# The expert layers of a streaming encoder trunk, written out pass by pass or as loops whose closing branch is hinted

## The chip, the cores and the metric

The kernel runs on one core of one Trainium2 chip. The metric is the device time of one execution in microseconds (us). The kernel before takes 1444.48 us, the median of 3 runs (1442.94 to 1446.16).

## The reference

Two layers run over 576 tokens, 512 of a prompt and 64 of a running stream. Layer 0 mixes tokens by RG-LRU and HGRN2 heads, layer 1 by an S5 state-space layer. After each mixer comes a mixture of experts, and after each of these four parts a LayerNorm. The change touches the mixture of experts alone:

```
probs = softmax(xt @ router_w + router_b)          # 16 experts in 4 groups of 4
# the best group, the top 2 experts in it, their normalised gates: combine (tokens, 16)
for e in range(16):
    h = silu(xt @ w_gate[e]) * (xt @ w_up[e])      # 1024 -> 512, twice
    y = y + combine[:, e:e+1] * (h @ w_down[e])    # 512 -> 1024
```

Everything is in float32. Each expert has three weight matrices of 2 MB.

## The kernel before

The router sorts the tokens by expert into blocks of 96 rows in HBM (`xg`), one block per expert. The expert stage takes the 16 blocks one after the other; its outputs go to `yg` and are gathered afterwards. Were a block too small, further rounds would run in a loop behind an `If`; with these inputs they don't run.

One expert is one pass. All five engines have their own program for it, and semaphores alone order them; there is no scheduler, the code is written out by hand and Python loops unroll it.

- SyncE (`experts_sp`) starts the three weight loads of an expert, each when its buffer is free: gate weights into `raw0`, up weights into `raw1`, down weights in turn into `raw2` and `raw3` (`down_home`). All loads of this queue follow one another.
- ScalarE (`experts_act`) copies each matrix to a rounded `whi` (`hi`), copies the transposed tokens (`xt_hi`), applies `silu`, and takes out the results (`ht_hi_`, `y_ev`).
- VectorE (`experts_dve`) forms the rest `wlo = raw - whi` (`lo`), whose end frees the buffer for the next load, and the same for tokens and hidden rows (`xt_lo`, `ht_lo_`), and multiplies the two halves (`h`).
- TensorE (`experts_pe`) multiplies in three parts (`mm3`: whi by the low tokens, wlo by the high, whi by the high). A pass is `up(0, it)`, the transposes `ht(it-1)`, `up(1, it)`, the transposes `xt(it+1)`, `down(it-1)`: 72 matmuls of 512 columns and 12 transposes. `up(0, it)` opens with waits for `silu`, `xtl` (the low tokens, line 744) and `lo0` (the low gate weights).
- GpSimd (`experts_pool`) loads the next token block and stores the finished one.

All the waits name a constant count. In each program the first and the last passes differ from the others.

Of the kernel before, what the change touches and what calls it, by code (L numbers as in the profile page):

```python
# [39 lines left out]
E = 16  # L40
# [19 lines left out]
def stream_kernel(nc, a, o):  # L60

    with ExitStack() as ctx:
# [14 lines left out]
        def sem(name):  # L77
            return ctx.enter_context(nc.semaphore(name))
# [62 lines left out]
        def l0(name, cols, low=False):  # L141
            cols = cols if isinstance(cols, list) else [cols]
            n = 4
            for c in cols:
                n *= c
            n = -(-n // 32) * 32
            where = l0b_at if low else l0_at
            t = at(name, [P] + cols, where[0])
            where[0] += n
            assert where[0] <= (TEMP_AT if low else SB_END), name  # L150
            return t
# [8 lines left out]
        ld = l0("ld", LRU_U)  # L160
# [74 lines left out]
        def s(name):  # L235
            if name not in S:
                S[name] = sem(name)
            return S[name]
# [14 lines left out]
        landed = {}  # L253
# [295 lines left out]
        def step_count(eng, l):  # L549
            eng.wait_ge(s("routed"), l + 1)  # L550
            return eng.value_load(nstep[0:1, 0:1], min_val=E, max_val=E * ROUNDS_MAX)
# [3 lines left out]
        xe_banks = ps[:, 4:6, :].rearrange("p a (k t) -> p a k t", t=P)[:, :, :, 0:CAP]  # L555
        h_bank = ps[:, 6, :].rearrange("p (k t) -> p k t", t=P)[:, :, 0:CAP]

        def down_home(e):

            return 2 + e % 2 if isinstance(e, int) else 2  # L560

        def experts_sp(sp_, l):
            L = f"_{l}"
            w3 = [a["moe_w_gate"][l].rearrange("e (p k) n -> p e k n", p=P),
                  a["moe_w_up"][l].rearrange("e (p k) n -> p e k n", p=P),
                  a["moe_w_down"][l].rearrange("e (p k) n -> p e k n", p=P)]

            def fetch(home, q, e):

                src = w3[q][:, e:e + 1] if isinstance(e, int) else w3[q][:, bass.ds(e, 1)]  # L570
                src = src.rearrange("p e k n -> p (e k) n")
                sp_.dma_start(raw[home][:].rearrange("p (k n) -> p k n", k=src.shape[1]), src
                              ).then_inc(s(f"ld{home}" + L), 16)

            def up_weights(q, e):
                sp_.wait_ge(s(f"lo{q}" + L), e)
                fetch(q, q, e)

            def down_weights(e):
                if e >= 2:  # L580
                    sp_.wait_ge(s("lo2" + L), e - 1)
                fetch(down_home(e), 2, e)

            for q in range(2):
                sp_.wait_ge(s("lo_done"), (9 + q, 20 + 2 * q)[l])
                fetch(q, q, 0)
            sp_.wait_ge(*mixed[l])
            down_weights(0)
            down_weights(1)
            up_weights(0, 1)  # L590
            up_weights(1, 1)
            down_weights(2)
            for e in range(2, E):
                if e >= 4:
                    down_weights(e - 1)
                up_weights(0, e)
                up_weights(1, e)
            down_weights(E - 1)
            steps = step_count(sp_, l)
            with sp_.If(steps > E):  # L600
                with sp_.Fori(E, steps) as it:
                    for q in range(3):
                        sp_.wait_ge(s(f"lo{q}" + L), it + extra[q])
                        fetch(q, q, it % E)

                sp_.wait_ge(*((s("rounds_over"), 1), (s("comb"), NT + 1))[l])

        def experts_pool(pool, l):
            L = f"_{l}"

            def load_x(it):
                pool.wait_ge(s("p_xt" + L), it)
                rows = xg[bass.ds(it * CAP, CAP)] if not isinstance(it, int) else xg[it * CAP:it * CAP + CAP]
                pool.dma_start(xe[0:CAP, :], rows).then_inc(s("xe" + L), 16)

            def store_y(it):
                pool.wait_ge(s("y_ev" + L), it + 1)
                rows = yg[bass.ds((it + 1) * CAP - CAP, CAP)] if not isinstance(it, int) else yg[it * CAP:it * CAP + CAP]
                pool.dma_start(rows, ysb[0:CAP, :]).then_inc(s("y_st" + L), 16)

            load_x(2)
            for it in range(2, E - 1):
                load_x(it + 1)
                store_y(it - 2)
            for it in range(E - 3, E - 1):
                store_y(it)
            pool.wait_ge(s("p_xt" + L), E)
            ln_gains_pool(pool, f"ffn{l}")
            store_y(E - 1)
            steps = step_count(pool, l)  # L630
            with pool.If(steps > E):
                with pool.Fori(E, steps) as it:
                    load_x(it)
                    store_y(it)
                    pool.wait_ge(s("y_st" + L), it * 16 + 16)

        def experts_act(act, l, early=None):
            L, sa = f"_{l}", nc.scalar

            def hi(q, it, done, landed=16):  # L640
                home = down_home(it) if q == 2 else q
                act.wait_ge(s(f"ld{home}" + L), 16 * (it // 2) + 16 if q == 2 and isinstance(it, int) else it * 16 + landed)
                if not (isinstance(it, int) and it == 0):
                    act.wait_ge(s(done + L), it)
                sa.activation(whi[q][:], raw[home][:], ACT.Copy).then_inc(s(f"hi{q}" + L), 1)  # L645
# [24 lines left out]
                sa.activation(ysb[0:CAP, :].rearrange("p (a c) -> p a c", a=2), ps[0:CAP, 2:4, :],  # L670
                              ACT.Copy).then_inc(s("y_ev" + L), 1)

            def step(it, prev=True, prev2=True, nxt=True, down=True):
                if prev and down:
                    hi(2, it - 1, "p_d")
                if prev2:
                    y_ev(it - 2)
                if prev:
                    ht_hi_(it - 1)
                silu(it)  # L680
                if not prev:
                    xe_copy(1, 1)
                if nxt:
                    hi(0, it + 1, "p_g")
                    xt_hi(it + 1)
                    hi(1, it + 1, "p_u")
# [3 lines left out]
            def xe_copy(e, half):  # L690
                act.wait_ge(s("ranked"), 5 * l + 2 + 2 * e + half)
                sa.activation(xe[0:CAP, 512 * half:512 * half + 512], ps[0:CAP, 2 + half, :], ACT.Copy).then_inc(s("r_exp"), 1)
# [8 lines left out]
            for tiles, n in ((slice(0, NT - 1), TT), (slice(NT - 1, NT), TILES[-1][1])):  # L701
                x = xtok[0:n, tiles, :]
                sa.activation(x, x, ACT.Copy, scale=ALPHA).then_inc(s("x_alpha"), 1)
            for it in range(2, E - 1):
                step(it)
            step(E - 1, nxt=False)
            last = down_home(E - 1)
            act.wait_ge(s(f"ld{last}" + L), 16 * (E // 2))
# [25 lines left out]
        def experts_dve(dve, l, early=None):  # L734
            L, v = f"_{l}", nc.vector

            def lo(q, it, done=0):
                dve.wait_ge(s(f"hi{q}" + L), it + (1 + done))
                home = down_home(it) if q == 2 else q
                v.tensor_tensor(wlo[q][:], raw[home][:], whi[q][:].bitcast(F32), ALU.subtract).then_inc(s(f"lo{q}" + L), 1)  # L740

            def xt_lo(it):
# [10 lines left out]
                dve.wait_ge(s("hth" + L), it + 1)  # L753
                v.tensor_tensor(ht_lo[:, :, 0:CAP], h_bank, ht_hi[:, :, 0:CAP].bitcast(F32), ALU.subtract).then_inc(s("htl" + L), 1)

            def step(it, prev=True, nxt=True, down=True):
                if prev and down:
                    lo(2, it - 1)
                if prev:
                    ht_lo_(it - 1)  # L760
                if nxt:
                    lo(0, it + 1)
                    h(it)
                    xt_lo(it + 1)
                    lo(1, it + 1)
# [3 lines left out]
            xt_lo(0)  # L769
            step(0, prev=False)  # L770
            step(1, down=False)
            for it in range(2, E - 1):
                step(it)
            step(E - 1, nxt=False)
            last = down_home(E - 1)
            for h_ in range(2):
# [22 lines left out]
        def experts_pe(pe, mm3, l):  # L799
            L, te = f"_{l}", nc.tensor  # L800
# [17 lines left out]
                rows_product(1, 0)  # L818

            def xt(it):  # L820
                if isinstance(it, int) and it == 1:
                    pe.wait_ge(s("r_exp"), 5 * l + 5)
                else:
                    pe.wait_ge(s("xe" + L), it * 16 - 16)
                pe.wait_ge(s("xtl" + L), it)
                x_turned()
# [42 lines left out]
            def step(it, prev=True, nxt=True):  # L869
                up(0, it, "p_g")  # L870
                if not prev:
                    rows_product(1, 1)
                if prev:
                    ht(it - 1)
                up(1, it, "p_u")
                if nxt:
                    xt(it + 1)
                if prev:
                    down(it - 1)

            xt_first()
            step(0, prev=False)
            for it in range(1, E - 1):
                step(it)
            up(0, E - 1, "p_g")
            ht(E - 2)
# [168 lines left out]
        def pre(name):  # L1055
# [3 lines left out]
        q = {n: pre(n) for n in ("are", "aim", "x", "y", "t", "e", "ex", "r", "k", "sn", "sh", "cm", "co", "nr", "den",  # L1059
                                 "ar", "ai", "fr", "fi", "w1", "w2", "sre", "sim")}  # L1060
# [1562 lines left out]
```

## Time and profile before

| | |
|---|---|
| median of 3 runs | 1444.48 us |
| the profiled execution, its time | 1440.31 us |
| its span (first to last instruction) | 1438.6 us |
| TensorE busy | 1248.0 us (87%) |
| VectorE busy | 996.1 us (69%) |
| ScalarE busy | 713.4 us (50%) |
| mean granted TensorE clock | 0.924 of full |

The page cuts the span into 40 equal slices of 36 us; the two expert stages are the two long runs in which the DMA digits stand at 8 and 9. PE is TensorE's matmuls, PEld its weight loads, DVE is VectorE, ACT ScalarE, POOL GpSimd, SP SyncE. An engine's sequencer reads the program and hands instructions to the engine's queue; a row with a q behind the engine's name is one of the sequencer. DMA queues of the kind "instruction" carry the program itself.

### The profile page before, as it was taken

What the parts mean: (1) busy time and instruction counts of PE and PEld (TensorE: products, weight loads), DVE (VectorE), ACT (ScalarE), POOL (GpSimd) and SP (SyncE); (2) the same over time, 40 slices, a digit from 0 to 9 for tenths busy, and PEclk for the clock granted to TensorE, in tenths of its full rate; (3) what the DMA queues carried; (4) which work ended last, traced back from release to release, by engine and by line L of the source; (5) the groups of instructions that cost most, each with busy time, mean ns of one, the idle gap of its engine ahead of it and who ended that gap; (6) DMA issues with size and microseconds to landing.
All of it is one profiled execution on the core that took longest, in us unless ns stands there. A gap on an engine that the chain in (4) does not pass through costs nothing. (4 is left out here: it accounts for less than half of the span.)

```text
span 1438.6 us, 16520 instructions
## 1 busy us (share of the span) xinstructions
PE 1248.0 (87%) x6833; PEld 962.8 (67%) x6833; DVE 996.1 (69%) x1061; ACT 713.4 (50%) x640; POOL 126.7 (9%) x189
## 2 busy tenths in 40 slices
PE   6899999798989999999296744899988999999974
PEld 5898888586466776777174634877854776777751
DVE  5885655535668887887788996442465678888857
ACT  4652323202367777776231734631353767777750
POOL 2000000000400000000300020000004000000012
PEclk9999999598999999999598786999989999999997
DMA  9532010153689999997736035351046899999937
GB/s 260 224 89 75 24 63 6 36 182 118 239 296 361 384 383 384 387 390 288 199 56 105 2 38 31 136 189 43 17 176 247 301 392 382 388 391 388 392 122 197
DMA packets 78950, 301.33 MB, mean 209 GB/s; under 512 B 22964, under 2 KB 40752, under 8 KB 66512
## 3 DMA queue, kind: packets, MB, share of 16 engines
q1 hardware_dynamic: 63128, 246.07, 49.1%
q0 software_dynamic: 15744, 54.18, 11.9%
q8 instruction: 55, 0.90, 0.3%
q14 instruction: 23, 0.19, 0.0%
HBM read 264.23 MB, written 33.64 MB: 207 GB/s over the span
## 5 line engine op out<-in xcount | busy, mean ns | idle before, releaser
L740 DVE TENSOR_TENSOR wlo<-raw,whi 128x4096 fp32r<-128x4096 f32 x92 | 404.6, 4422 | 125.5 <-ACT whi L645 124.6
L645 ACT ACTIVATE whi<-raw 128x4096 fp32r<-128x4096 f32 x92 | 332.8, 3627 | 67.9 <-DMA raw<-in_moe_w_gate 35.3
L2440 PE MATMUL ps<-whi,xet_lo 128*96 128x512 f32 x528 | 212.7, 403 | 13.3 <-issue 12.8
L2442 PE MATMUL ps<-whi,xet_hi 128*96 128x512 f32 x528 | 208.6, 395 | 0.0
L2441 PE MATMUL ps<-wlo,xet_hi 128*96 128x512 f32 x528 | 208.3, 394 | 0.0
L2440 PEld LDWEIGHTS ps<-whi,xet_lo 128*96 128x96 f32 x528 | 87.0, 165 | 56.3 <-issue 23.5
L2440 PE MATMUL ps<-ft_hi,wlo 128*128 128x288 f32 x384 | 120.5, 314 | 3.1 <-DVE wlo L2185 3.1
L2441 PE MATMUL ps<-ft_lo,whi 128*128 128x288 f32 x384 | 117.3, 306 | 0.0
L2442 PE MATMUL ps<-ft_hi,whi 128*128 128x288 f32 x384 | 117.1, 305 | 0.0
L2442 PEld LDWEIGHTS ps<-whi,xet_hi 128*96 128x96 f32 x528 | 85.5, 162 | 36.7 <-issue 0.2
L2441 PEld LDWEIGHTS ps<-wlo,xet_hi 128*96 128x96 f32 x528 | 85.9, 163 | 33.7 <-issue 1.1
L2440 PE MATMUL ps<-whi,ft_lo 128*120 128x512 f32 (+1 forms) x240 | 96.7, 403 | 12.0 <-DVE ft_lo L1433 6.3
L2440 PE MATMUL ps<-whi,ht_lo 128*96 128x512 f32 x240 | 96.4, 402 | 0.0
L2442 PE MATMUL ps<-whi,ft_hi 128*120 128x512 f32 (+1 forms) x240 | 95.4, 398 | 0.0
L2441 PE MATMUL ps<-wlo,ft_hi 128*120 128x512 f32 (+1 forms) x240 | 95.3, 397 | 0.0
L2442 PE MATMUL ps<-whi,ht_hi 128*96 128x512 f32 x240 | 94.7, 395 | 0.0
L2441 PE MATMUL ps<-wlo,ht_hi 128*96 128x512 f32 x240 | 94.6, 394 | 0.0
L2440 PEld LDWEIGHTS ps<-ft_hi,wlo 128*128 128x128 f32 x384 | 76.8, 200 | 4.9 <-issue 3.9
L2441 PEld LDWEIGHTS ps<-ft_lo,whi 128*128 128x128 f32 x384 | 76.5, 199 | 0.3
L2442 PEld LDWEIGHTS ps<-ft_hi,whi 128*128 128x128 f32 x384 | 76.1, 198 | 0.0
L2440 PEld LDWEIGHTS ps<-whi,ft_lo 128*120 128x120 f32 (+1 forms) x240 | 43.4, 181 | 24.9 <-DVE ft_lo L1433 6.6
L1702 DVE TENSOR_TENSOR sg<-sg,ps 120x512 f32<-120x512 f32 (+1 forms) x10 | 6.9, 686 | 70.5 <-ACT sg L1408 70.5
(463 smaller groups left out, 2124.1 us busy)
## 6 DMA issues: line engine op xcount, KB each, us to landing
raw<-in_moe_w_gate SPq DMA_DIRECT2D x32, 2048.0 KB, 10.0
raw<-in_moe_w_up SPq DMA_DIRECT2D x32, 2048.0 KB, 10.0
raw<-in_moe_w_down SPq DMA_DIRECT2D x32, 2048.0 KB, 12.5
yg<-ysb POOLq DMA_DIRECT2D x32, 384.0 KB, 9.4
xe<-xg POOLq DMA_DIRECT2D x28, 384.0 KB, 9.0
raw<-in_w_in_ab SPq DMA_DIRECT2D x16, 512.0 KB, 6.5
raw<-in_w_out_s SPq DMA_DIRECT2D x4, 2048.0 KB, 9.4
xg<-zeros POOLq DMA_DIRECT2D x4, 1536.0 KB, 14.7
```

The costliest lines, as they stand in the source:

```text
L645: sa.activation(whi[q][:], raw[home][:], ACT.Copy).then_inc(s(f"hi{q}" + L), 1)
L740: v.tensor_tensor(wlo[q][:], raw[home][:], whi[q][:].bitcast(F32), ALU.subtract).then_inc(s(f"lo{q}" + L), 1)
L1702: tt(sg[j % 2][0:n, :], sg[j % 2][0:n, :], ps[0:n, 2 * (j % 2), :], M).then_inc(s("mix1_glu"), 1)
L2440: te.matmul(out, l_lo, r_hi, start=first, stop=False)
L2441: te.matmul(out, l_hi, r_lo, start=False, stop=False)
L2442: return te.matmul(out, l_hi, r_hi, start=False, stop=last)
```

## The change

The middle passes of each engine's program become a loop (`Fori`): passes 1 to 14 on TensorE, 2 to 14 on GpSimd, and in pairs, since the down weights alternate between two buffers, passes 2 to 13 on ScalarE and VectorE and the loads for experts 3 to 15 on SyncE. The waits in a loop compare a semaphore with a register that is worked out from the loop's counter, and DMA addresses come from registers too. With `hint_back_edge` each pass opens with an instruction that announces that its closing branch is taken. The order of the work on each engine stays, and so do its tiles and buffers.

```
-        def down_home(e):
-            return 2 + e % 2 if isinstance(e, int) else 2
+        def down_home(e, odd=None):
+            if odd is None:
+                odd = e % 2 if isinstance(e, int) else 0
+            return 2 + odd
...
-            for e in range(2, E):
-                if e >= 4:
-                    down_weights(e - 1)
+            for e in (2, 3):
                 up_weights(0, e)
                 up_weights(1, e)
+            with nc.Fori(2, E // 2, engines=[sp_.engine], hint_back_edge=True) as pair:
+                for odd in range(2):
+                    down_weights(2 * pair - 1 + odd, 1 - odd)
+                    up_weights(0, 2 * pair + odd)
+                    up_weights(1, 2 * pair + odd)
...
-            for it in range(2, E - 1):
+            with nc.Fori(2, E - 1, engines=[pool.engine], hint_back_edge=True) as it:
                 load_x(it + 1)
                 store_y(it - 2)
...
-            for it in range(2, E - 1):
-                step(it)
+            with nc.Fori(1, E // 2 - 1, engines=[act.engine], hint_back_edge=True) as pair:
+                step(2 * pair, before=(pair - 1, 1))
+                step(2 * pair + 1, before=(pair, 0))
+            step(E - 2)
...
-            for it in range(2, E - 1):
-                step(it)
+            with nc.Fori(1, E // 2 - 1, engines=[dve.engine], hint_back_edge=True) as pair:
+                step(2 * pair, odd=1)
+                step(2 * pair + 1, odd=0)
+            step(E - 2)
...
-            for it in range(1, E - 1):
+            with nc.Fori(1, E - 1, engines=[pe.engine], hint_back_edge=True) as it:
                 step(it)
```

On SyncE before, the loads stand one behind the other from expert 3 on. `raw_49` is `raw0`, `raw_50` is `raw1`, `raw_165` is `raw2` and `raw_169` is `raw3`.

```order
L572 DMA raw_49<-in_moe_w_gate 128x4096 [waits lo0_0]
L572 DMA raw_50<-in_moe_w_up 128x4096 [waits lo1_0]
L572 DMA raw_169<-in_moe_w_down 128x4096 [waits lo2_0]
L572 DMA raw_49<-in_moe_w_gate 128x4096 [waits lo0_0]
L572 DMA raw_50<-in_moe_w_up 128x4096 [waits lo1_0]
L572 DMA raw_165<-in_moe_w_down 128x4096 [waits lo2_0]
```

On SyncE in the changed kernel the same place holds this loop, two experts to a pass.

```order
L598 BRANCH_PREFETCH_HINT
L598 ISA
L574 ISA [waits lo2_0]
L574 DMA raw_169<-in_moe_w_down 128x4096
L574 ISA [waits lo0_0]
L574 DMA raw_49<-in_moe_w_gate 128x4096
L574 DMA raw_50<-in_moe_w_up 128x4096 [waits lo1_0]
L574 DMA raw_165<-in_moe_w_down 128x4096 [waits lo2_0]
L578 REGISTER_ALU
L574 ISA [waits lo0_0]
L598 REGISTER_ALU
L598 COMPARE_AND_BRANCH
```

The ISA rows are fused register operations. The order of the loads is the same; for the gate weights the wait has moved from the load to a register operation ahead of it.

On TensorE before, one pass follows the other with nothing between them; these rows are the end of `down` and the start of the next `up(0, it)`, `whi_166` and `wlo_167` being the split down weights, `whi_51` and `wlo_53` the gate weights.

```order
L2440 MATMUL ps<-whi_166,ht_lo 96x512
L2441 MATMUL ps<-wlo_167,ht_hi 96x512
L2442 MATMUL ps<-whi_166,ht_hi 96x512
L2440 MATMUL ps<-whi_51,xet_lo 96x512 [waits silu_0,xtl_0,lo0_0]
L2441 MATMUL ps<-wlo_53,xet_hi 96x512
L2442 MATMUL ps<-whi_51,xet_hi 96x512
```

On TensorE in the changed kernel the head of the loop, and in the last two rows its end, read so.

```order
L842 MATMUL ps<-ident,xe 128x96 [waits xtl_0,r_exp]
L894 UNCONDITIONAL_BRANCH
L894 BRANCH_PREFETCH_HINT
L894 ISA
L2451 MATMUL ps<-whi_51,xet_lo 96x512 [waits silu_0,xtl_0,lo0_0]
L2452 MATMUL ps<-wlo_53,xet_hi 96x512
...
L894 REGISTER_ALU
L894 COMPARE_AND_BRANCH
```

Between two passes there are now four instructions of the sequencer: an addition, the branch, the hint and a register operation; three more stand inside the pass.

## Rows read from the trace of the kernel before

**Rows 1.** The page: busy sums, the DMA slices, the instruction queues.
```profile
PE 1248.0 (87%) x6833; PEld 962.8 (67%) x6833; DVE 996.1 (69%) x1061; ACT 713.4 (50%) x640; POOL 126.7 (9%) x189
DMA  9532010153689999997736035351046899999937
q8 instruction: 55, 0.90, 0.3%
q14 instruction: 23, 0.19, 0.0%
```
**Rows 2.** TensorE's time line: start us, us; the transposes that open 13 passes apart.
```profile
417.29 1.02 PE L831 MATMUL ps<-ident,xe 96*128 96x96 f32 x8
655.95 1.02 PE L831 MATMUL ps<-ident,xe 96*128 96x96 f32 x8
...
1128.61 0.35 PE L831 MATMUL ps<-ident,xe 96*128 96x96 f32 x2
1365.85 0.35 PE L831 MATMUL ps<-ident,xe 96*128 96x96 f32 x2
...
583.81 0.35 PE L831 MATMUL ps<-ident,xe 96*128 96x96 f32 x2
601.79 0.35 PE L831 MATMUL ps<-ident,xe 96*128 96x96 f32 x2
```
**Rows 3.** Busy us by stretch: length, then each engine; clock, DMA share, GB/s.
```profile
417.30:656.00 238.70, 234.99 (x1094) 168.03 (x1093) 195.38 (x78) 179.36 (x93) 13.19 (x26) 1.00 0.98 375
1128.60:1366.00 237.40, 235.57 (x1095) 168.00 (x1094) 195.42 (x78) 179.60 (x93) 13.17 (x26) 1.00 0.99 378
```
**Rows 4.** Time line of one pass, engine by engine, with the idle time before.
```profile
580.46 3.63 ACT L645 ACTIVATE whi<-raw 128x4096 fp32r<-128x4096 f32 x1 [0.97 <-DMA raw<-in_moe_w_gate]
...
584.12 4.42 DVE L740 TENSOR_TENSOR wlo<-raw,whi 128x4096 fp32r<-128x4096 f32 x1 [3.04 <-ACT whi L645]
589.06 0.94 DVE L744 TENSOR_TENSOR xet_lo<-ps,xet_hi 128x768 fp32r<-128x768 f32 x1
...
588.57 0.33 SPq L572 DMA_DIRECT2D raw<-in_moe_w_gate  x1
...
590.26 0.40 PE L2440 MATMUL ps<-whi,xet_lo 128*96 128x512 f32 x1
```
**Rows 5.** Line 838, 583 to 590.5 us: duration ns min/median/max, first and last start.
```profile
L838 PEldq EVENT_SEMAPHORE  x1: 3967/3967/3967, 586.1 to 586.1; - x1
```
**Rows 6.** DMA queues, 417.3 to 656 us, then 1128.6 to 1366: packets, MB, share.
```profile
q8 instruction: 9, 0.15, 0.2%
...
q8 instruction: 8, 0.13, 0.2%
```
**Rows 7.** DMA queues and issues, 525 to 544.6 us; last row 598.6 to 616.5.
```profile
q8 instruction: 1, 0.02, 0.3%
raw<-in_moe_w_gate SPq DMA_DIRECT2D x1, 2048.0 KB, 11.5
...
raw<-in_moe_w_gate SPq DMA_DIRECT2D x1, 2048.0 KB, 9.8
```
**Rows 8.** Lines 551 and 903, sequencer's instructions: duration ns min/median/max.
```profile
L551 SPq FUSED_REGOPS  x2: 168/177/186, 654.1 to 1363.8; - x2
L551 PEldq TENSOR_LOAD <-nstep x2: 310/401/492, 681.6 to 1391.1; - x2
L551 PEldq FUSED_REGOPS  x2: 151/156/160, 682.2 to 1391.4; - x2
...
L903 PEldq COMPARE_BRANCH  x2: 223/295/367, 682.5 to 1391.7; - x2
```
**Rows 9.** DMA issue alone, 953 to 963 us; SyncE's waits, 417.3 to 656.
```profile
raw<-in_moe_w_gate SPq DMA_DIRECT2D x1, 2048.0 KB, 8.0
...
SPq L572 <- DVE wlo L740: 230.4, 39, 11.5
```
**Rows 10.** Groups by line: the indirect DMAs of GpSimd.
```profile
L348 POOL DMA_INDIRECT xg<-xtok,slot x20 | 31.8, 1588 | 246.6 <-issue 246.6
```
**Rows 11.** Waits from 580 to 600 us: us in total, times, longest.
```profile
POOL xe L614 <- PE ps L831: 7.3, 1, 7.3
DVE wlo L740 <- ACT whi L645: 3.0, 1, 3.0
ACT ht_hi L664 <- PE ps L850: 1.3, 1, 1.3
```

More of the change, by code:

```diff
@@ L577, in up_weights, with down_weights @@
                 fetch(q, q, e)
-            def down_weights(e):
-                if e >= 2:
+            def down_weights(e, odd=None):
+                if not (isinstance(e, int) and e < 2):
                     sp_.wait_ge(s("lo2" + L), e - 1)
-                fetch(down_home(e), 2, e)
+                fetch(down_home(e, odd), 2, e)
             for q in range(2):
@@ L638, in experts_act, with hi @@
             L, sa = f"_{l}", nc.scalar
-            def hi(q, it, done, landed=16):
-                home = down_home(it) if q == 2 else q
-                act.wait_ge(s(f"ld{home}" + L), 16 * (it // 2) + 16 if q == 2 and isinstance(it, int) else it * 16 + landed)
+            def hi(q, it, done, landed=16, pair=None, odd=None):
+                home = down_home(it, odd) if q == 2 else q
+                if q == 2 and pair is None and isinstance(it, int):
+                    pair = it // 2
+                act.wait_ge(s(f"ld{home}" + L), it * 16 + landed if pair is None else pair * 16 + 16)
                 if not (isinstance(it, int) and it == 0):
@@ L671, in y_ev, with step @@
                               ACT.Copy).then_inc(s("y_ev" + L), 1)
-            def step(it, prev=True, prev2=True, nxt=True, down=True):
+            def step(it, prev=True, prev2=True, nxt=True, down=True, before=(None, None)):
                 if prev and down:
-                    hi(2, it - 1, "p_d")
+                    hi(2, it - 1, "p_d", pair=before[0], odd=before[1])
                 if prev2:
@@ L735, in experts_dve, with lo @@
             L, v = f"_{l}", nc.vector
-            def lo(q, it, done=0):
+            def lo(q, it, done=0, odd=None):
                 dve.wait_ge(s(f"hi{q}" + L), it + (1 + done))
-                home = down_home(it) if q == 2 else q
+                home = down_home(it, odd) if q == 2 else q
                 v.tensor_tensor(wlo[q][:], raw[home][:], whi[q][:].bitcast(F32), ALU.subtract).then_inc(s(f"lo{q}" + L), 1)
@@ L754, in ht_lo_, with step @@
                 v.tensor_tensor(ht_lo[:, :, 0:CAP], h_bank, ht_hi[:, :, 0:CAP].bitcast(F32), ALU.subtract).then_inc(s("htl" + L), 1)
-            def step(it, prev=True, nxt=True, down=True):
+            def step(it, prev=True, nxt=True, down=True, odd=None):
                 if prev and down:
-                    lo(2, it - 1)
+                    lo(2, it - 1, odd=odd)
                 if prev:
@@ L820, in xt @@
             def xt(it):
-                if isinstance(it, int) and it == 1:
+                if isinstance(it, int):
                     pe.wait_ge(s("r_exp"), 5 * l + 5)
```

## The prediction

> **What bounds the kernel now.** I read the page first, for where the stages lie. TensorE is busy for 87% of the span, and in the two expert stages the DMA digits stand at 8 and 9 at the same time [rows 1]. So two things are full there together, and the next views have to say which one waits. The time line of TensorE gives the length of a pass: the transposes of line 831 open at 583.81 and, one pass later, at 601.79, which is 17.98 us; from 417.29 to 655.95 and from 1128.61 to 1365.85 there are 13 passes each, 238.66 and 237.24 us, or 18.36 and 18.25 us a pass [rows 2]. A pass of 17.98 us is TensorE without a pause (its 84 matmuls one behind the other); 13 of them would be 233.7 us. So TensorE loses 4.9 and 3.5 us, 8.4 us in all, to waiting. The view by stretch gives the lower figure: 238.70 - 234.99 and 237.40 - 235.57 us not busy, 5.5 us in all, with the 16 DMA engines at 0.98 and 0.99 and 375 to 378 GB/s [rows 3]. TensorE and the weight loads thus run neck and neck, and what is to be had in this stage without moving bytes or matmuls is 5.5 to 8.4 us.
>
> Where does TensorE wait? One pass shows the chain [rows 4]. ScalarE starts on the gate weights at 580.46, when their load has landed (it had waited 0.97 us for it), and takes 3.63 us; VectorE subtracts from 584.12 for 4.42 us, then splits the tokens at 589.06 for 0.94 us, to 590.00; TensorE's next `up(0, it)` is in its first matmuls at 590.26. The load of the gate weights is what this chain hangs on. TensorE's sequencer stands at this very place, the head of a pass, in the wait of line 838: there it arrives at 586.1 and is held for 3.97 us, to 590.05 [rows 5], while the engine still works off the matmuls queued before. So at the head of each pass, just where the loop's branch comes, the sequencer is about 4 us ahead of its engine and has nothing to do.
>
> **The change, part by part.** No matmul, copy or byte of weights goes away. What goes, comes and is delayed:
>
> 1. *The program becomes shorter.* TensorE runs 6833 matmuls and as many weight loads [rows 1], some 13,700 instructions and a few hundred waits. Queue q8 brought 55 packets and 0.90 MB, 16.4 KB each [rows 1]: that is one packet per 250 instructions, so I take q8 as TensorE's program. A pass has 84 matmuls, 84 weight loads and about 10 others, 178 instructions or 0.71 of a packet; 13 passes are 9.3 packets, and the two stretches have 9 and 8 of them [rows 6]. In the loop the body is shorter than a packet, is stored once, and need not be fetched again. So about 17 packets go from the stages in which the DMA engines are full. By bytes this is little: 0.28 MB at 376 GB/s is 0.7 us, the lower end of the gain. But a packet sits on one engine of the 16, and 0.3% of 16 engines over 1438.6 us, by 55, is 1.3 us on that engine (rounded shares, so 1.0 to 1.5); a weight load has landed only when the last of the 16 is done. In the pass from 525 to 544.6 us, which holds one such packet, the gate load took 11.5 us, and in the one from 598.6 to 616.5, which has none, 9.8 [rows 7]. A late gate load is what the chain above passes on to TensorE. If each of the 17 packets holds the chain up by 0.25 to 0.5 us, they make 4.3 to 8.5 us, about all of TensorE's waiting. The gain lies between 0.7 and 8.4 us; I take 4.5, nearer to the lower of the two measures of the waiting (5.5), since the first passes of a stage wait for other reasons.
>
> 2. *The branch of TensorE.* Between two passes come an addition, the branch, the hint and a register operation. Rows exist for two: a branch takes 223 to 367 ns on this engine, a register operation 151 to 160 [rows 8]. The hint has no row; its bounds are nothing and the dearest instruction of this sequencer, 492 ns [rows 8]; I take 160 as for the register operation. The addition counts as another 160. That is 0.37 + 0.16 + 0.16 + 0.16 = 0.85 us, at most 1.2, against the 3.97 us that the sequencer is held there anyway [rows 5]. Cost nothing; if that cover were gone, 28 passes by 0.85 us would be 24 us. The three register instructions inside the pass, 0.5 us, fall where the queue is full.
>
> 3. *SyncE.* The wait for the gate buffer now stands on a register operation, 168 to 186 ns [rows 8], with the load behind it, and the address comes from a register. The load alone is issued in 0.33 us [rows 4]; with a register's address no row shows it. The bounds are 0.33 and the 1.59 us of an indirect DMA [rows 10], of which I take 0.5. So the load starts 0.2 to 1.5 us later, likely 0.35. A gate load with the queue to itself lands after 8.0 us [rows 9], in the stage after 9.8 or more [rows 7]: it spends about 2 us behind the loads before it, and a later issue only shortens that. Cost nothing up to 1.8 us; SyncE itself has 230 of 239 us to spare [rows 9].
>
> 4. *ScalarE, VectorE, GpSimd.* ScalarE has a wait of 1.3 us ahead of `ht_hi_`, VectorE one of 3.0 us ahead of the gate weights, GpSimd one of 7.3 us [rows 11]; a branch once in two passes (or, on GpSimd, each pass) and register operations of 0.15 to 0.21 us vanish in these. On ScalarE three or four operations a pass, 0.6 us, take half of its 1.3.
>
> 5. *Leaving the loops and the end of the stage.* The hint is wrong once per loop. What the next packet then costs is not shown; nothing and the 3.97 us of lead are the bounds, on TensorE twice. I put 1 us for this and for waits that end 0.05 us later, 28 times.
>
> The sum, against the profiled execution's own 1440.31 us (1.7 us more than its span): -4.5 + 1.0 = -3.5, or 1436.8. The median of the runs lies 4.2 us above that execution, so **the time is 1441.0 us**, 0.24% less.
>
> **The skill against the first step.** The Trainium skill (Runtime: NRT & Kernel Launch, Instruction fetch mechanics) says that the program is fetched in blocks in order of address, that only two are held, and that a taken branch to a block that isn't held makes the engine wait for a fetch, for which reason it prefers code that is written out. The packet size here agrees with its 16 KiB; no run here has shown a backward branch. By that rule a body that crosses a block's edge would fetch in every pass, and the sum would be that of the second rival below.
>
> **The rivals.**
>
> *The waiting has nothing to do with the program's fetches.* For it: 17 packets are 0.3 MB among 170, and the DMA share is 0.98 to 0.99 with or without them [rows 3, 6], so the loads may be slow by their own bytes. Against it: the two gate loads above. Then the gain is the 0.7 us of bytes, the cost 1: 1444.5 + 0.3, that is 1443 to 1447.
>
> *Each pass fetches its own block.* The place is the head of each loop: the hint makes the fetcher bring the branch's target whether or not it is held, or the body crosses an edge. Then TensorE has 28 packets where it had 17, and the other four engines, whose q14 packets are half as large (0.19 MB in 23) [rows 1], have 6 passes on each of three and 13 on GpSimd, 62 in two layers, or 31 of full size: 42 more in all. At 0.25 us each, +10 us; at 0.5, +21 us, and more if a fetch takes longer than the 3.97 us of lead. For it: the hint is given in each pass, and nothing in the profile says that a held block isn't fetched again. Against it: the body of 178 is shorter than a packet's 250. It decides as soon as q8 has more packets than now. Its time is 1455.
>
> *All of TensorE's waiting goes.* -8.4 and no cost: 1436. For it only that a pass of 17.98 us occurs at all; the first passes after a stage's start speak against it.
>
> **How the numbers follow.** The forecast has 0.44, no connection 0.31, fetching in each pass 0.19, all waiting gone 0.06. The likeliest case alone runs from 1437.5 to 1444. The range has to reach up to the cheap half of the third case and to small costs that I set at nothing, so it is 1434 to 1454. A measurement of this kernel tells about 0.2%, 2.9 us, from no change: faster is below 1441.6, slower above 1447.4. Of the forecast's 0.44 some 0.28 lie below 1441.6 and 0.16 within; of the second case 0.28 within, 0.01 below and 0.02 above; of the third 0.18 above and 0.01 within; the fourth is below. Faster 0.35, same 0.45, slower 0.20.
>
> **What would show it.** In the profile after, q8 should fall from 55 packets to about 37, and to none or one in a stretch of the loop; the passes should come nearer to 17.98 us, and TensorE's time not busy in the two stretches fall below 5.5 us. The sequencer should still be held in its wait at the head of a pass for close to 4 us less 0.85. The issue rows of the loads show what a register's address costs; gate loads should take no more than 10 us. The forecast is wrong if q8 rises, if passes of more than 18.4 us appear at every turn of a loop, or if the fetches go and the passes stay at 18.3 us, for then the weight loads themselves are the bound.

## The result, and the profile after

The changed kernel takes **1433.68 us** (median of 4 runs, 1432.57 to 1434.85), the kernel before 1443.96 us beside it (1442.94 to 1446.16): a ratio of 0.993, interval 0.9914 to 0.9945. Run again in a later group it took 1436.77 us against 1444.19, ratio 0.9946 (0.9925 to 0.9967); 9 to 12 us less had been expected of this repeat, it was 7.4. So the change gives 7 to 10 us, 0.5 to 0.7%. The forecast was 1441.0 us, 3.5 less than the kernel before; the direction was right, the size less than half of what came.

The page after, its lines that answer to [rows 1]:

```profile
PE 1247.8 (87%) x6833; PEld 965.3 (67%) x6833; DVE 997.8 (70%) x1061; ACT 713.2 (50%) x640; POOL 123.8 (9%) x189
DMA  9532010152689999997736044351046899999937
q8 instruction: 38, 0.62, 0.2%
q14 instruction: 20, 0.16, 0.0%
```

The same matmuls run as long as before; q8 has 38 packets where it had 55. TensorE's time line after, at the places of [rows 2]:

```profile
417.62 1.02 PE L842 MATMUL ps<-ident,xe 96*128 96x96 f32 x8
652.03 1.02 PE L842 MATMUL ps<-ident,xe 96*128 96x96 f32 x8
...
1125.00 1.02 PE L842 MATMUL ps<-ident,xe 96*128 96x96 f32 x8
1360.50 1.02 PE L842 MATMUL ps<-ident,xe 96*128 96x96 f32 x8
```

Thirteen passes take 234.41 and 235.50 us instead of 238.66 and 237.24. From the end of the first stretch to the start of the second it is 472.97 us (652.03 to 1125.00), before 472.66: nothing was won or lost outside the expert stages. Busy time in the two stretches (columns as in [rows 3]):

```profile
417.60:652.05 234.45, 234.36 (x1094) 168.55 (x1093) 196.11 (x78) 179.42 (x93) 13.18 (x26) 1.00 0.98 381
1125.00:1360.55 235.55, 234.82 (x1094) 168.23 (x1093) 196.05 (x78) 179.19 (x93) 13.16 (x26) 1.00 0.98 379
```

TensorE was not busy for 0.09 and 0.73 us; before, it was 3.7 and 1.8 us. The DMA engines moved 381 and 379 GB/s, where they had moved 375 and 378. In the first stretch no packet of q8 is left, and one of q14 (in the second there is none of either); these are the DMA rows of that stretch (kind: packets, MB, share; issues with their median us to landing):

```profile
q1 hardware_dynamic: 5428, 79.24, 84.4%
q0 software_dynamic: 2853, 10.05, 14.0%
q14 instruction: 1, 0.01, 0.0%
...
raw<-in_moe_w_gate SPq DMA_DIRECT2D x13, 2048.0 KB, 9.7
```

Of before, the same row of the gate loads reads 10.0, in either stretch. It is only 0.3 us, but it is what ScalarE and then TensorE wait for. A pass of before in which TensorE stands still shows the chain: ScalarE waits 2.75 us for the gate weights, and TensorE 1.36 us ahead of the next `up(0, it)`.

```profile
451.86 3.62 ACT L645 ACTIVATE whi<-raw 128x4096 fp32r<-128x4096 f32 x1 [2.75 <-DMA raw<-in_moe_w_gate]
...
461.51 0.44 PE L2440 MATMUL ps<-whi,xet_lo 128*96 128x512 f32 x1 [1.36 <-issue]
```

All of TensorE's idle time that the time line of before shows in the two stretches, 5.2 us at 8 places, stands ahead of this product of `whi` and `xet_lo`. The groups of ScalarE's copies, of before and then of after (busy us, mean ns, idle time before them and its releasers):

```profile
L645 ACT ACTIVATE whi<-raw 128x4096 fp32r<-128x4096 f32 x92 | 332.8, 3627 | 67.9 <-DMA raw<-in_moe_w_gate 35.3 <-DMA raw<-in_moe_w_up 25.7 <-PE ps L2442 6.7
```

```profile
L652 ACT ACTIVATE whi<-raw 128x4096 fp32r<-128x4096 f32 x92 | 333.4, 3628 | 51.4 <-DMA raw<-in_moe_w_gate 18.8 <-PE ps L2453 18.3 <-DMA raw<-in_moe_w_up 14.0
```

ScalarE's wait for gate weights falls from 35.3 to 18.8 us; 18.3 us are now spent waiting for TensorE, before 6.7. So in more of the passes the weights are there first and TensorE comes last; gate and up weights are still waited for, 32.8 us in all. One pass after, at the place of [rows 4]:

```profile
579.80 4.42 DVE L749 TENSOR_TENSOR wlo<-raw,whi 128x4096 fp32r<-128x4096 f32 x1 [2.76 <-ACT whi L652]
...
584.39 0.33 SPq L574 DMA_DIRECT2D raw<-in_moe_w_gate  x1
...
584.74 0.95 DVE L753 TENSOR_TENSOR xet_lo<-ps,xet_hi 128x768 fp32r<-128x768 f32 x1
...
586.26 0.39 PE L2451 MATMUL ps<-whi,xet_lo 128*96 128x512 f32 x1
```

VectorE has the tokens split at 585.69, 0.57 us before TensorE starts on them at 586.26; before, it was 0.26 us (590.00 and 590.26). TensorE stands still in neither of these two passes: in the pass of [rows 4] too its matmuls follow one another at 0.24 us across the place, the one of 590.26 standing between these:

```profile
590.02 0.40 PE L2442 MATMUL ps<-whi,ht_hi 128*96 128x512 f32 x1
590.50 0.39 PE L2441 MATMUL ps<-wlo,xet_hi 128*96 128x512 f32 x1
```

What this pair of passes shows is 0.3 us more slack, not a wait that went. The wait of TensorE's sequencer there (as [rows 5], from 578 to 587 us), and the loop's own instructions in the first stretch:

```profile
L849 PEldq EVENT_SEMAPHORE  x1: 3084/3084/3084, 582.7 to 582.7; - x1
```

```profile
L894 PEldq ALU_OP  x13: 32/32/32, 419.9 to 636.1; - x13
L894 PEldq COMPARE_BRANCH  x13: 220/220/248, 420.0 to 636.2; - x13
L894 PEldq BRANCH_PREFETCH_HINT  x13: 31/31/36, 420.3 to 636.5; - x13
L894 PEldq FUSED_REGOPS  x13: 41/41/41, 420.4 to 636.5; - x13
```

The turn of the loop costs the sequencer 0.32 us (0.032 + 0.220 + 0.031 + 0.041), and it is still held for 3.08 us behind it; over the 13 passes of the first stretch it is held there for 2.29 to 3.76 us. On SyncE (answering to [rows 8] and to the issue row of [rows 4]):

```profile
L574 SPq FUSED_REGOPS  x36: 37/46/77, 435.5 to 1347.4; - x36
L574 SPq DMA_DIRECT2D raw<-in_moe_w_gate x32: 327/333/370, 297.9 to 1347.5; - x32
```

### The profile page after: what moved, and what is told of

The parts are those of the page before. It is cut to its first block and busy times, and to the rows that moved or that the text cites. A ratio compares the mean times of both kernels' runs of the same rounds, so it can differ in the third digit from the quotient of the medians.

```text
span 1433.3 us, 17280 instructions
## 1 busy us (share of the span) xinstructions
PE 1247.8 (87%) x6833; PEld 965.3 (67%) x6833; DVE 997.8 (70%) x1061; ACT 713.2 (50%) x640; POOL 123.8 (9%) x189
## 5 line engine op out<-in xcount | busy, mean ns | idle before, releaser
L652 ACT ACTIVATE whi<-raw 128x4096 fp32r<-128x4096 f32 x92 | 333.4, 3628 | 51.4 <-DMA raw<-in_moe_w_gate 18.8
## 6 DMA issues: line engine op xcount, KB each, us to landing
raw<-in_moe_w_down SPq DMA_DIRECT2D x32, 2048.0 KB, 11.5
```

## The experiments

**Theory 1**: 17 packets of TensorE's program sat on single DMA engines in stages in which all 16 were full; each could hold up a weight load, and TensorE waited at the head of the pass. **Theory 2**: the loops of the other engines (order, timing of the loads) gave the time. **Theory 3**: the hint did. **Theory 4**: what had cost was TensorE waiting for its own code, not the transfers. **Theory 5** is told at the last transfer experiment. All runs together; "packets" are those of q8 and q14 in the two stretches of 13 passes, "not busy" is TensorE's in both, from one profiled execution each. The runs fall into several groups; each ratio is to the kernel before as it ran in the same group, so kernels of different groups are compared by their ratios:

| kernel | median us | ratio to before, interval | packets q8, q14 | not busy, us |
|---|---|---|---|---|
| before | 1443.96 | 1 | 17, 7 | 5.5 |
| changed, first group | 1433.68 | 0.993 (0.9914 to 0.9945) | 0, 1 | 0.8 |
| changed, again (c1) | 1436.77 | 0.9946 (0.9925 to 0.9967) | 1, 1 | 3.9 |
| e1 loop on TensorE alone | 1438.52 | 0.9953 (0.9938 to 0.9969) | 1, 7 | 4.0 |
| e2 loops on all but TensorE | 1443.5 | 0.999 (0.9978 to 1.0002) | 17, 1 | 8.0 |
| e3 no hint | 1436.19 | 0.9947 (0.9928 to 0.9965) | 0, 3 | 2.2 |
| e4 two passes in the body | 1436.57 | 0.9944 (0.9927 to 0.996) | 0, 1 | 3.9 |
| e5 seven passes in the body | 1438.16 | 0.9965 (0.995 to 0.998) | 6, 1 | 1.7 |
| e6 long code on GpSimd | 1448.62 | 1.0031 (1.0016 to 1.0045) | 0, 35 | 13.0 |
| e7 16 KB more a pass, spread | 1434.33 | 0.9936 (0.9915 to 0.9957) | 2, 1 | 0.4 |
| e8 control for e6 (waits in the loop) | 1440.3 | 0.9988 (0.9974 to 1.0002) | 1, 2 | 4.0 |
| e9 16 KB more a pass, in one packet | 1440.3 | 0.9984 (0.9969 to 0.9999) | 0, 1 | 4.3 |
| e10 long code on GpSimd, fitted | 1447.01 | 1.0026 (1.0013 to 1.004) | 1, 34 | 9.8 |
| e11 control for e10 | 1436.91 | 0.9958 (0.9943 to 0.9972) | 1, 1 | 2.7 |

A single profile's "not busy" differs by some 3 us between executions of one kernel (0.8 and 3.9 for the changed one); the medians carry the verdicts.

**One engine's loop, and all but that one.** e1 is the kernel before with TensorE's loop, e2 the changed kernel without it:

```
-            for it in range(1, E - 1):
+            with nc.Fori(1, E - 1, engines=[pe.engine], hint_back_edge=True) as it:
                 step(it)
```

> The kernel before with one edit: TensorE's 14 middle passes of each layer stand in a loop with the hint; SyncE, ScalarE, VectorE and GpSimd keep their written-out passes. Theory 1 (the time comes from TensorE's program packets, which no longer land among the weight loads of the two expert stages): nearly the whole gain, 1433 to 1436 us, q8 instruction about 38 packets, start-to-start of the passes 17.99 us in layer 0. Theory 2 (it comes from the loops of the engines that issue and split the weights, by their order or their timing): 1441 to 1445 us although q8 falls to about 38.

> The changed kernel with TensorE's passes written out again; the loops of the four other engines stay. Theory 1: the gain is gone, 1442 to 1446 us, q8 instruction about 55 packets, 17 of them in the two expert stages. Theory 2: 1433 to 1437 us with 55 packets.

TensorE's loop alone gives 0.9953, and the four others without it 0.999, an interval that includes no change. In e2 TensorE is not busy for 3.2 and 4.8 us of the stretches (first fence, busy time by stretch), and the 17 packets are back in them (second fence, DMA queues):

```profile
415.50:654.00 238.50, 235.29 (x1094) 168.34 (x1093) 195.47 (x78) 178.30 (x93) 13.18 (x26) 1.00 0.98 375
1128.20:1368.50 240.30, 235.49 (x1093) 168.27 (x1092) 195.41 (x78) 178.00 (x93) 13.17 (x26) 1.00 0.98 373
```

```profile
q8 instruction: 9, 0.15, 0.2%
...
q8 instruction: 8, 0.13, 0.2%
```

This falls against theory 2 for the greater part. e1 came out 2.5 us above the range given: the other engines' written-out code still brought 7 packets of q14 into its stretches, where the changed kernel has 1. At the price found below (0.31 us each) the 6 more are an estimated 1.9 us. By the ratios 1.0 us (c1) to 3.3 us (first group) lie between e1 and the changed kernel, but the intervals overlap, so that this is the reason isn't shown. From these runs comes a price for TensorE's own packets: e1 has 16 fewer than the kernel before and gains 0.0047 of 1444 us, 6.8 us or 0.42 us each (0.28 to 0.56 by its interval); c1 has 16 fewer than e2 and gains 0.0044, 6.4 us or 0.40 us each.

**The hint, and the length of the body.** e3 removes `hint_back_edge=True` from all loops. e4 and e5 lengthen TensorE's body:

```
-            with nc.Fori(1, E - 1, engines=[pe.engine], hint_back_edge=True) as it:
-                step(it)
+            with nc.Fori(0, 2, engines=[pe.engine], hint_back_edge=True) as part:
+                for j in range(7):
+                    step(7 * part + (1 + j))
```

> The changed kernel without the hint in any of its loops; the loops stay. Theory 1, by which a branch back inside the block that the engine already holds brings no packet with or without a hint: 1433 to 1435.5 us, 38 packets of q8, one branch of TensorE up to some 0.4 us and hidden. Theory 3 (the hint is what keeps a branch from emptying or refetching the engine's instruction queue): a fetch or a stall of 0.4 to 1 us at each of 26 branches of TensorE, 1444 to 1460 us, with 26 more packets if it fetches.

> The changed kernel with two passes in TensorE's loop body (7 trips with the hint instead of 13 or 14), some 350 slots and so longer than one block of 256 slots. Theory 1, by blocks of 16 KB of which the engine holds the one it runs and the next: every trip goes over a block edge and back, 1 to 2 packets for each of the 7 trips of both layers, 14 to 28 more packets of q8 (52 to 66), and the gain mostly gone, 1440 to 1447 us. If the engine keeps several blocks: 38 packets and 1433 to 1436 us.

> The changed kernel with seven passes in TensorE's loop body, some 1250 slots or five blocks of 16 KB, two trips. Of one and of two passes no packet came in the loops. If the engine keeps only a few blocks, every trip fetches its five again: about 17 more packets of q8 in the two stages (55 in all), and by both theories 1 (the packets delay weight loads that share their DMA engine) and 4 (TensorE waits for its own code) the gain goes, 1441 to 1446 us. If it keeps five blocks: 44 or fewer packets, and 2 to 4 us at most of the gain lost.

Without the hint the time is the changed kernel's (0.9947 beside 0.9946), q8 has 38 packets, and TensorE's branch takes what it took with it. The rows of line 894 without hint, first stretch:

```profile
L894 PEldq COMPARE_BRANCH  x13: 207/208/228, 419.2 to 638.7; - x13
L894 PEldq FUSED_REGOPS  x13: 41/41/41, 419.5 to 638.9; - x13
```

Theory 3 falls. Two passes in the body brought no packet into the stretches either, against my expectation for theory 1 by blocks. With seven passes the DMA rows by half of layer 0's loop (417 to 525 us, the first trip; 525 to 650, the second) read:

```profile
q8 instruction: 3, 0.05, 0.2%
q14 instruction: 1, 0.01, 0.0%
...
q1 hardware_dynamic: 2988, 43.60, 87.2%
q0 software_dynamic: 1530, 5.37, 13.7%
```

The first trip fetches its code, the second nothing, and in layer 1 it is the same (3 packets and none): TensorE still held the first trip's seven passes, an estimated 1270 instructions (7 by the 178 of a pass and a few register operations) or five packets of 16 KB, when it branched back over them. The branch itself took at most 254 ns. The Trainium skill (Runtime: NRT & Kernel Launch, Instruction fetch mechanics) speaks of a window of two such blocks and a stall behind a branch out of it; by that window e5's second trip would have had to fetch again. The same section of the Trainium skill gives TensorE room for 2048 instructions, and with that the run agrees. q8 has 46 packets in all in e5, 2 more than I had set as the most. Whether the six in the stretches cost time stays open: 0.9965 lies above the changed kernel's 0.9946, but the intervals overlap.

**Whose code it is.** e6 and e10 leave TensorE's loop alone and write out GpSimd's passes, each with waits that are already satisfied, two to an instruction, for length alone. e8 and e11 execute the same waits in GpSimd's loop. In e6 and e8 there are 170 behind the load and 170 behind the store, in e10 and e11 190 and 130:

```
-            with nc.Fori(2, E - 1, engines=[pool.engine], hint_back_edge=True) as it:
+            for it in range(2, E - 1):
                 load_x(it + 1)
+                for _ in range(190):
+                    pool.wait_ge(s("p_xt" + L), 1)
                 store_y(it - 2)
+                for _ in range(130):
+                    pool.wait_ge(s("p_xt" + L), 1)
```

> The changed kernel, TensorE still in its loop, but GpSimd's 26 passes written out with 170 satisfied waits in each, so that GpSimd's program has as much more code in these stages as TensorE's had before (4450 slots, 17 times 16 KB). GpSimd itself has about 17 us of idle time in a pass. Theory 1: it makes no difference whose code it is, so the packets on the DMA engines take most of the gain away, 1440 to 1446 us. Theory 4 (what cost was TensorE waiting for its own code): 1432 to 1436 us, as the changed kernel, with as many packets as before.

> The control for the run with GpSimd's long code: the same 340 satisfied waits in each of GpSimd's passes, but in its loop, so that they are executed as often and stand in the program once. Theory 1 (the packets that bring the code were the cost): as the changed kernel, ratio 0.993 to 0.996, 1433 to 1438 us, packets as in the changed kernel. If the waits themselves were the cost (GpSimd late with the rows of the next expert or with a store): 1444 to 1450 us, as with the long code.

> GpSimd's long code once more, with its waits arranged so that they fit into its idle time: the two halves of 85 took 8.0 us each, and behind the store only 7.25 us are idle, so the load of the next expert's rows was issued late. Now 190 satisfied waits (95 instructions, about 8.9 us) stand behind the load, where 9.7 us are idle, and 130 (65 instructions, about 6.1 us) behind the store. About 4160 slots of code, 16 times 16 KB in 33 packets of 8 KB. Theory 1: 0.2 to 0.5 us for each 16 KB packet's worth or more, 4 to 9 us above the looped twin of this run.

> The looped twin: the same 320 waits a pass in GpSimd's loop, in the program once. If the first control was slow because the load was issued late, this one is as the changed kernel, 1433 to 1437 us, ratio 0.993 to 0.996. If waits on GpSimd cost by being executed at all, 1440 us again; then only the difference to the long code speaks on the packets.

e6 was slower than the kernel before, and above the range expected, but its control e8 was slow too. The two differ the way theory 1 says (1.0031 and 0.9988), but with a control that lost time by itself the pair settled nothing. GpSimd's time line in e8 shows a flaw of the control:

```profile
490.66 0.51 POOL L619 DMA_DIRECT2D xe<-xg  x1 [8.00 <-issue]
```

The 85 instructions behind the store took 8.00 us, longer than the 7.25 that were idle there, so the load of the next expert's rows went out late, at 8 of 12 places in the first stretch. In e11 (and in e10) that is so at one place of 12, and the same row waits for TensorE again, as in the changed kernel:

```profile
488.56 0.51 POOL L619 DMA_DIRECT2D xe<-xg  x1 [7.25 <-PE ps L846]
```

e11 takes 1436.91 us, as the changed kernel; e10, which differs by the written-out code alone, 1447.01. Busy time in the stretches of e10, then the instruction packets in them, then the stretches of e11, which have one packet of q14 and one of q8:

```profile
417.80:659.10 241.30, 235.99 (x1093) 167.76 (x1092) 195.35 (x78) 177.38 (x93) 13.19 (x26) 1.00 0.98 371
1135.20:1375.10 239.90, 235.41 (x1094) 167.93 (x1093) 195.42 (x78) 178.69 (x93) 13.17 (x26) 1.00 0.98 374
```

```profile
q14 instruction: 18, 0.15, 0.2%
...
q14 instruction: 16, 0.13, 0.1%
```

```profile
414.70:649.60 234.90, 234.47 (x1093) 168.29 (x1092) 196.24 (x78) 179.31 (x93) 13.22 (x26) 1.00 0.98 381
1122.60:1359.60 237.00, 234.75 (x1094) 168.02 (x1093) 195.62 (x78) 179.17 (x93) 13.21 (x26) 1.00 0.98 378
```

33 packets of 8 KB more (34 against 1; q8 brings one in each kernel) cost 1447.01 - 1436.91 = 10.1 us, 0.31 us each, or 0.6 us for 16 KB. That is a little more than the 4 to 9 us expected. They are GpSimd's, and the engine that waits is TensorE, which fetched no more code than in e11. ScalarE's copies show the way that it takes, of e10 and then of e11:

```profile
L656 ACT ACTIVATE whi<-raw 128x4096 fp32r<-128x4096 f32 x92 | 331.2, 3624 | 84.6 <-DMA raw<-in_moe_w_gate 41.8 <-DMA raw<-in_moe_w_up 39.5 <-PE ps L2457 3.2
```

```profile
L656 ACT ACTIVATE whi<-raw 128x4096 fp32r<-128x4096 f32 x92 | 333.0, 3628 | 56.6 <-DMA raw<-in_moe_w_gate 23.6 <-DMA raw<-in_moe_w_up 17.8 <-PE ps L2457 15.1
```

The waits for gate and up weights nearly double, from 41.4 to 81.3 us. TensorE's idle time in the time lines of the stretches, 9.5 us in e10 and 2.5 us in e11, again stands ahead of the products of `whi` and `xet_lo` alone, and none ahead of the transposes of the tokens that GpSimd loads; so late tokens aren't the reason. This is the decisive pair: theory 1 is shown as far as program packets in these stages delay the weight loads and cost TensorE time whoever's program they carry. Theory 4 isn't needed: TensorE's own packets, 0.4 us each by e1 and e2, cost no more than as many bytes of GpSimd's. Why loads issued less than 1 us late should have cost e8 time against the changed kernel (3.5 us by the medians, 6.1 by the ratios) stays open.

**Plain data in place of code.** e7 and e9 add one transfer to each of GpSimd's 26 looped passes, from a weight row in DRAM to a spare place in DRAM, in e7 of 4096 values, in e9 of 4093:

```
                 load_x(it + 1)
                 store_y(it - 2)
+                pool.dma_start(dose_d[bass.ds(it + E * l, 1)].rearrange("q a b -> q (a b)"),
+                               a["moe_w_gate"][l].rearrange("e (p k) n -> p e (k n)", p=P)[0:1, bass.ds(it, 1)]
+                               .rearrange("p e x -> p (e x)")).then_inc(s("st_out"), 16)
```

> The changed kernel with one more transfer in each of GpSimd's 26 passes: one row of 16 KB, DRAM to DRAM, its result unused. If it goes as one packet on one DMA engine, theory 1: some 0.3 to 0.6 us for each of those that fall on a weight load, 4 to 12 us in all, 1438 to 1446 us. Theory 4: 1433 to 1436 us. If it is split over the 16 DMA engines, theory 1 too gives no more than 1 us (0.04 us on each engine by the 0.61 us of a 16 KB weight packet).

> The extra transfer of each of GpSimd's passes once more, now of 4093 instead of 4096 values, a length that does not divide into 16 equal parts. The 16 KB row went as 16 packets of 1 KB on the 16 engines and cost nothing. If this one goes as one packet on one DMA engine, theory 1 in the form that a single engine's packet holds up a weight load: 0.2 to 0.5 us for each, 5 to 12 us, 1439 to 1447 us. If program packets cost by something else than the engine they sit on (theory 5): 1433 to 1438 us. If it is split again, 1433 to 1438 us and nothing is learned of one engine.

The packet counts of the changed kernel, e7 and e9:

```profile
DMA packets 78930, 301.03 MB, mean 210 GB/s; under 512 B 22964, under 2 KB 40752, under 8 KB 66512
```

```profile
DMA packets 79762, 301.46 MB, mean 211 GB/s; under 512 B 23380, under 2 KB 41584, under 8 KB 67344
```

```profile
DMA packets 79762, 301.46 MB, mean 210 GB/s; under 512 B 23770, under 2 KB 41558, under 8 KB 67318
```

e7 has 832 packets more: 416 under 512 B (the signals, 16 for each of 26 transfers) and 416 from 512 B to 2 KB, 16 pieces of 1 KB each. In e9 under 8 KB there are 26 fewer than in e7: these went as one packet each, and the other pieces became mere signals. Spread over the 16 engines the 0.43 MB cost nothing (0.9936); in 26 whole packets they cost 0.9984 - 0.9936 = 0.0048 of 1444 us, 6.9 us or 0.27 us each (6.0 us and 0.23 by the medians, from different groups of runs). The bytes are the same, GpSimd issues the same number of transfers; what differs is that one engine of the 16 has it all. That speaks for theory 1 in its narrow form and against theory 5, that program packets cost by something other than the engine that they sit on. Whether it is the whole price is open: a plain 16 KB packet costs 0.23 to 0.27 us, one of TensorE's program 0.4, with intervals that overlap, and two of GpSimd's 8 KB packets 0.6.

## Why the prediction was right or wrong

*Step 1, the mechanism: right. Its size: wrong, and with it the result.* q8 has 38 packets (37 expected), none in the looped stretches; in layer 0 ten passes running take 17.99 or 18.00 us; the gate loads land after 9.7 and 9.8 us at the median. But of the bounds 0.7 and 8.4 us I took 4.5. The whole change gave 7.4 to 10.3 us, and TensorE's loop alone 6.8 (e1). Three things in the term failed.

First, the sum was cut down without need. The price that I took for a packet, 0.25 to 0.5 us, holds: it is 0.42 by e1 and 0.40 by e2. By it the 17 packets came to 4.3 to 8.5 us, and I went below the waiting in one profile, since "the first passes of a stage wait for other reasons". They don't here. The first passes of the two stretches of before took 17.88 and 17.99 us, and the longest of the first stretch are its third and its eighth, 19.55 and 19.70 us. These rows are the start of its second, third and fourth pass (the first starts at 417.29):

```profile
435.17 1.02 PE L831 MATMUL ps<-ident,xe 96*128 96x96 f32 x8
453.53 1.02 PE L831 MATMUL ps<-ident,xe 96*128 96x96 f32 x8
473.08 1.02 PE L831 MATMUL ps<-ident,xe 96*128 96x96 f32 x8
```

After the change all 13 passes of the first stretch together lose 0.09 us.

Second, I left the packets of q14 out of this step. Six of their seven went too, by the price from e10 and e11 an estimated 1.9 us. With the 6.4 to 6.8 us for q8 that makes 8.3 to 8.7, within what came.

Third, the upper bound. The 8.4 us (or 5.5 not busy) were read from one execution of 1440.31 us, while the runs shown lay at 1442.94 to 1446.16. I carried those 4.2 us over as an addition that the change would not touch. Where two profiles can be compared, the difference lies in the two stages: e2, with the same 17 packets, took 1442.97 us, 2.7 more than the profiled kernel before, and its two stretches are 478.8 us where those are 476.1, also 2.7 more; of the changed kernel, the stretches of c1's profile are 3.7 us longer than those of the first group's, and its execution 2.8 us. For a usual execution of the kernel before itself it isn't shown, since one alone was profiled. If it holds there, the term's upper end should have been about 12 us (8.4 + 4.2) and the likeliest value about 8, estimates made afterwards. The low end of the range, 1434, was then too high by a few us: the first median stood just under it, the second, 1436.77, inside.

*Step 2, TensorE's branch: right, and dearer in the forecast than in fact.* 0.32 us where I counted 0.85; register operations take 41 ns, not 150 to 160, which were rows of a place after a load from memory. The cover of about 4 us held: 3.08 us of it are left in the pass shown, 2.29 or more in each pass of the first stretch. The pass in which I read the chain, that of [rows 4], was one in which TensorE lost nothing; that its waits stand at this place is right all the same, as the row of 461.51 above shows.

*Step 3, SyncE: right.* The issue takes 0.33 us with a register's address as with a constant one (0.5 taken, 1.59 the bound), and the register operation before it 46 ns, not 168 to 186.

*Step 4, the other engines: right.* e2, which has these loops alone, is not slower than before.

*Step 5, leaving the loops, +1 us: nothing of it is seen.* The time from one stage's passes to the next one's is 472.97 us against 472.66.

*The rivals.* That the waiting had nothing to do with fetches is refuted by e10 against e11. The two gate loads that I held against it, 11.5 and 9.8 us, prove little: in the first stretch of before the loads issued in the nine passes with a packet of q8 took 8.3 to 11.5 us, those in the other four 9.5 to 11.4. That each pass fetches its own block is refuted twice over: no packet came with one pass in the body, nor at the second trip with seven. The fourth case, all of TensorE's waiting goes (1436), was given 0.06 and came nearest. Not all waiting goes in each execution, however: c1's profile has 3.9 us not busy in stretches with two program packets; what makes those is open.

*The weighing of the rule of the Trainium skill* did no harm to the sum, but it fed the second rival's 0.19. It asked less than I took from it, too: a body of 178 instructions, shorter than a packet, that crosses one edge lies in two blocks, as many as that rule says are held. The same section of the Trainium skill (Runtime: NRT & Kernel Launch, Instruction fetch mechanics) holds that the cost of crossing a block's edge is mostly hidden, and that kernels prefer code that is written out. The runs here differ: with the DMA engines at 0.98 each such fetch of TensorE's cost about 0.4 us, and written-out code was the dearer form.

No variant beat the changed kernel by more than the runs can tell: without the hint, and with two passes in the body, it is the same.

## What to carry to other kernels

Where the DMA engines are full and the compute engine waits for the last piece of each load, count the program's own packets in that stage: here one of GpSimd's 8 KB cost 0.3 us and one of TensorE's 16 KB 0.4, and it was TensorE that waited either way. Loop first the program that brings the most packets; the loop's turn of 0.32 us cost nothing here, where the sequencer was held at its head for over 2 us anyway. And when the profiled execution is faster than the median, don't carry the difference over as a constant: ask in which stage the usual execution is longer, for a change there acts on it too.

## What the runs showed of the hardware that was not expected

- TensorE keeps about five 16 KB packets of program at least: a body of an estimated 1270 instructions ran a second time without a fetch, in both layers (e5).
- Program packets of one engine delay another: 33 packets of 8 KB of GpSimd's code cost 10.1 us, and TensorE did the waiting (e10, e11).
- A hint before a back branch changes neither the time (0.9947 without, 0.9946 with) nor the branch much (208 ns without, 220 with).
- A row of 4096 values went out as 16 packets of 1 KB, one of 4093 values as a single packet, at a price of 6 to 7 us for 26 of them.
